# A trunk of two decoder layers: the selection of tokens built before the input's low parts, which GpSimd makes, and gate transposes moved into the first products

**Profile.** How to read it: one execution, slowest core, us unless ns; L and a number is a source line. 1 busy time by engine, 2 the same in 40 slices (tenths; PEclk the granted TensorE clock), 3 DMA queues, 4 the chain that set the end, 5 groups by cost and what they waited for, 6 DMA issues and landing times.

```text
span 1629.5 us, 19716 instructions
## 1 busy us (share of the span) xinstructions
PE 1585.8 (97%) x7997; PEld 892.0 (55%) x7997; DVE 384.0 (24%) x827; ACT 304.5 (19%) x608; POOL 69.1 (4%) x88
## 2 busy tenths in 40 slices
PE   8999999999999999999999999999999999998995
PEld 7878868574344454333348788585733333333331
DVE  2222221052222211222221232212622112122213
ACT  1022011131222211112120230121422111111211
POOL 2000020020000000000020000201100000000000
PEclk9999999999999999999999999999999999999998
DMA  9246444568999999999992363419799999999995
GB/s 347 88 172 242 143 146 157 199 230 331 420 421 421 421 412 415 422 421 417 413 391 103 145 243 130 148 59 351 278 417 421 421 421 422 421 420 421 420 413 238
DMA packets 114603, 509.96 MB, mean 313 GB/s; under 512 B 8514, under 2 KB 16836, under 8 KB 72020
## 3 DMA queue, kind: packets, MB, share of 16 engines
q1 hardware_dynamic: 113952, 508.59, 78.4%
q0 software_dynamic: 224, 0.12, 0.0%
q10 hardware_dynamic: 340, 0.02, 0.0%
HBM read 507.64 MB, written 1.05 MB: 312 GB/s over the span
## 4 chain that ended last, share of the span: by engine, by line
PE 86%; SPq 6%; DMA 5%; DVE 2%; issue 1%; ACT 1%; DVEq 0%; ACTq 0%
PE work L862 40%; PE work L1324 23%; PE work L1367 11%; SPq L638 6%; DMA arena<-in_w_up 4%; PE moe_sum L1256 4%; PE work L1215 4%; PE moe_sum L1194 1%; PE work L1350 1%; DMA ring<-in_w_xk 1%; PE work L1222 0%; PE work L918 0%; PE work L1027 0%; PE work L1050 0%; PE work L1062 0%
## 5 line engine op out<-in xcount | busy, mean ns | idle before, releaser
L1324 PE MATMUL work<-ring,arena 128*64 128x512 f32 x1456 | 335.8, 593 | 5.9 <-DMA ring<-in_w_up 5.9
L862 PE MATMUL work<-XT,ring 128*128 128x256 f32 (+1 forms) x1408 | 280.5, 360 | 1.3 <-DVE arena L1909 1.3
L862 PEld LDWEIGHTS work<-XT,ring 128*128 128x128 f32 x1408 | 247.6, 190 | 32.6 <-issue 3.0
L1324 PEld LDWEIGHTS work<-ring,arena 128*64 128x64 f32 x1456 | 107.4, 137 | 210.3 <-issue 200.6
L1367 PE MATMUL work<-ring,hidden 128*64 128x512 f32 x736 | 168.1, 598 | 2.1 <-DVE hidden L2119 2.1
L1324 PE MATMUL work<-arena 128*64 128x512 f32 x576 | 141.3, 593 | 5.1 <-DMA arena<-in_w_up 5.1
L2126 DVE TENSOR_TENSOR out_lo<-work,out_hi 128x512 fp32r<-128x512 f32 x128 | 88.5, 691 | 230.7 <-ACT out_hi L1643 230.7
L862 PE MATMUL work<-ring,arena 128*128 128x512 f32 (+1 forms) x336 | 140.4, 577 | 0.0
L2115 DVE SCALAR_TENSOR_TENSOR hidden<-hidden,slot_gate,work 128x256 f32<-128x256 f32 x64 | 30.7, 480 | 409.8 <-ACT hidden L1637 409.8
L1643 ACT CAST out_hi<-work 128x512 fp32r<-128x512 f32 x128 | 75.0, 586 | 236.5 <-PE work L1367 236.5
L1637 ACT ACTIVATE hidden<-work 128x256 f32<-128x256 f32 x64 | 24.6, 385 | 421.2 <-PE work L1324 421.2
(11 more groups left out here) (232 smaller groups left out, 1271.8 us busy)
## 6 DMA issues: line engine op xcount, KB each, us to landing
ring<-in_w_down SPq DMA_DIRECT2D x92, 1024.0 KB, 17.5
ring<-in_w_gate SPq DMA_DIRECT2D x90, 1024.0 KB, 17.6
ring<-in_w_up SPq DMA_DIRECT2D x90, 1024.0 KB, 19.4
arena<-in_w_down SPq DMA_DIRECT2D x36, 1024.0 KB, 18.1
arena<-in_w_gate SPq DMA_DIRECT2D x36, 1024.0 KB, 17.6
arena<-in_w_up SPq DMA_DIRECT2D x36, 1024.0 KB, 19.2
ring<-in_w_in SPq DMA_DIRECT2D x28, 1024.0 KB, 13.2
ring<-in_w_mix_out SPq DMA_DIRECT2D x8, 1024.0 KB, 12.4
```

The lines of the kernel that those rows point to most:

```text
L862: mm = pe.matmul(dst, a, b, start=(k == 0), stop=(k == len(pairs) - 1))
L1324: mm = pe.matmul(work[0][rows, :], gathered_pair(b, c, k)[:, rows], w, start=(c == 0), stop=(c == KC - 1))
```

**Starting point.**

- time, median of 3 runs: 1632.02 us (1630.7 to 1633.58)
- the profiled execution: 1631.27 us, span 1629.5 us
- TensorE busy: 1585.8 us (97%)
- VectorE, ScalarE, GpSimd busy: 384.0 us, 304.5 us, 69.1 us
- mean DMA rate: 313 GB/s; 419 to 422 GB/s over most of the expert stages
- chain that ended last: PE 86%, SPq 6%, DMA 5%, DVE 2%

**Reference program.**

```python
def route(x2, w_router, router_bias):
    scores = jax.nn.sigmoid((x2 @ w_router).astype(jnp.float32))
    sel = scores + router_bias.astype(jnp.float32)
    ...                      # the best 4 of 8 groups, by the sum of their two best scores
    _, idx = lax.top_k(jnp.where(expert_mask, sel, -jnp.inf), TOP_K)
    w = jnp.take_along_axis(scores, idx, axis=-1)
    w = w / jnp.sum(w, axis=-1, keepdims=True) * ROUTE_SCALE
    return jnp.sum(jax.nn.one_hot(idx, N_EXPERTS, dtype=jnp.float32) * w[..., None], axis=-2)

def experts(args):
    xt, gt = args
    hid = jax.nn.silu(jnp.einsum('btd,edf->btef', xt, w_gate)) * jnp.einsum('btd,edf->btef', xt, w_up)
    return jnp.einsum('btef,efd->btd', hid * gt[..., None], w_down)

shared = (jax.nn.silu(x @ ws_gate) * (x @ ws_up)) @ ws_down
x = layer_norm(DEEPNORM_ALPHA * x + routed + shared, ln3_g[l], ln3_b[l])
```

**Change tried.** GpSimd makes both low parts of the input, and VectorE builds the selection as soon as both are there and the positions are known. ScalarE rounds the second tile after the first activation of the shared expert. TensorE waits for each work bank of the first gather by itself, and these banks are taken in another order. The gates are finished and multiplied into the selection between VectorE's copies of the gather; the transposes of the gated selection move from after the gather's fifth chunk to the middle of the first pair's gate/up products.

```diff
--- before.py
+++ after.py
@@ -61,6 +61,7 @@
 BODY_PAIRS = 2 * BATCH
 BODIES = PAIRS // BODY_PAIRS
 FIRST_BANKS = (3, 1, 2)
+HEAD_BANKS = (3, 2, 1)
 RING_USES = 3 * BODY_PAIRS // UNITS
 PADDED = EXPERTS + 2 * BATCH
 MASKED = -1e30
@@ -814,6 +815,11 @@
                         root(which, t)
                         apply_norm(which, t)
                 for t in range(TT):
+                    pool.wait_ge(ln_applied, l * 3 + 3)
+                    pool.wait_ge(x_hi_ready, l * TT + (t + 1))
+                    pool.tensor_tensor(by_chunk(x_lo, t), in_chunks(X, t), by_chunk(x_hi, t).bitcast(F32),
+                                       ALU.subtract).then_inc(x_split_ready, 1)
+                for t in range(TT):
                     root(2, t)
                 if l < DEPTH - 1:
                     for t in range(TT):
@@ -1224,29 +1230,29 @@
                     mm.then_inc(gated_filled, 1)
 
 
-                for b in range(WORK):
-                    last = SETUP_USES + max(n for n in range(n_jobs) if n % WORK == b) // WORK + 1
-                    if last > seen.get(b, -1):
-                        pe.wait_ge(taken[b], l * BANK_USES[b] + last)
-                        seen[b] = last
+                wait_job(l, "router", 0)
                 pe.wait_ge(seeded, l * TT + TT)
                 pe.wait_ge(x_split_ready, l * TT + TT)
 
-                def gather_first(batch, between=None):
+                def gather_first(batch, banks, between=None):
 
                     pe.wait_ge(sel_ready, snap(pe, batch + (l + 1)))
                     for c in range(KC):
                         if c >= 3:
                             pe.wait_ge(gather_ready[(c - 3) % 2], snap(pe, batch * (KC // 2) + ((c - 3) // 2 + 1)))
-                        gather(c, FIRST_BANKS[c % 3])
+                        elif banks is HEAD_BANKS and c > 0:
+                            wait_job(l, "place" if c == 1 else "shared", c // 2)
+                        gather(c, banks[c % 3])
                         if c == 0 and between:
                             between()
-                        if c == 4:
+                        if c == 4 and banks is FIRST_BANKS:
                             pe.wait_ge(sel_gate_ready, snap(pe, batch + (l + 1)))
                             transpose_gated(0)
-                    pe.wait_ge(gated_ready, snap(pe, batch + 1))
-
-                gather_first(snap(pe, base * 2))
+                    if banks is FIRST_BANKS:
+                        pe.wait_ge(gated_ready, snap(pe, batch + 1))
+
+                gather_first(snap(pe, base * 2), HEAD_BANKS)
+                wait_job(l, "shared", 0)
 
                 def scatter(b, k, order):
 
@@ -1284,7 +1290,7 @@
                             scatter_straight(1, BATCH - 1, pairs)
                             scatter_crossed(1, BATCH - 1, pairs)
 
-                        gather_first(batch, finish_last)
+                        gather_first(batch, FIRST_BANKS, finish_last)
                     for q in range(BODY_PAIRS):
                         b, k = q // BATCH, q % BATCH
                         early = b == 0 or gathers_on(j)
@@ -1326,6 +1332,10 @@
                                                w, start=(c == 0), stop=(c == KC - 1))
                             if c % (KC // 2) == KC // 2 - 1:
                                 mm.then_inc(gate_up_done, 1)
+                            if leads and c == KC // 2 - 1:
+                                pe.wait_ge(gather_ready[0], (batch + b + 1) * (KC // 2))
+                                pe.wait_ge(sel_gate_ready, selections + 1)
+                                transpose_gated(3)
 
                         if l == DEPTH - 1 and j == 1:
                             add_shared(q // 4, q // 2 % 2, q % 2)
@@ -1592,15 +1602,14 @@
                 take(act.activation(score, w[:, 0:TT * P].rearrange("p (t e) -> p t e", t=TT)[:, :, 0:EXPERTS], ACT.Sigmoid),
                      l, "router")
                 for t in range(TT):
-                    if t == 1:
-                        act.wait_ge(ln_applied, l * 3 + 3)
-                        round_input(1)
-                        seed(1)
                     w = wait_filled(act, l, "shared", t)
                     act.activation(shared_act[:, :, t * P:(t + 1) * P], w[:, 0:2 * P].rearrange("p (m t) -> p m t", m=2),
                                    ACT.Silu).then_inc(shared_act_ready, 1)
                     if t == 0:
+                        act.wait_ge(ln_applied, l * 3 + 3)
+                        round_input(1)
                         seed(0)
+                        seed(1)
 
                 def take_gather(b, c, bank, count):
                     act.wait_ge(gather_filled[c % 2], count)
@@ -1611,12 +1620,14 @@
                     act.wait_ge(gated_filled, count)
                     act.copy(gated, work[bank][:, :].rearrange("p (k t) -> p k t", k=BATCH)).then_inc(gated_ready, 1)
 
-                def gather_first(batch):
+                def gather_first(batch, banks):
 
                     for c in range(0, KC, 2):
-                        take_gather(0, c, FIRST_BANKS[c % 3], snap(act, batch * (KC // 2) + (c // 2 + 1)))
-                        if c == 2:
+                        take_gather(0, c, banks[c % 3], snap(act, batch * (KC // 2) + (c // 2 + 1)))
+                        if c == 2 and banks is FIRST_BANKS:
                             take_gated(0, snap(act, batch + 1))
+                    if banks is HEAD_BANKS:
+                        take_gated(3, snap(act, batch + 1))
                     act.wait_ge(selT_ready, snap(act, batch + 1))
                     act.wait_ge(slot_gate_ready, snap(act, batch + 1))
 
@@ -1626,7 +1637,7 @@
                     halves = snap(act, body * (2 * BODY_PAIRS))
                     batch = snap(act, body * 2)
                     if j is None:
-                        gather_first(batch)
+                        gather_first(batch, FIRST_BANKS)
                     for q in range(BODY_PAIRS):
                         b, k = q // BATCH, q % BATCH
                         early = b == 0 or gathers_on(j)
@@ -1645,7 +1656,7 @@
                         if k == 2 and early:
                             take_gated(3, batch + (b + 2))
 
-                gather_first(snap(act, base * 2))
+                gather_first(snap(act, base * 2), HEAD_BANKS)
                 with act.Fori(0, LONG_BODIES - 1) as i:
                     expert_body(act.snap(base + i), 0)
                 if l < DEPTH - 1:
@@ -1973,14 +1984,7 @@
                 add_and_normalize(l, "xo", 1, between=lambda: tile_transposed(l, "xT2", 1, 0))
                 tile_transposed(l, "xT2", 1, 1)
 
-                def split(t):
-
-                    dve.wait_ge(x_hi_ready, l * TT + (t + 1))
-                    dve.tensor_tensor(by_chunk(x_lo, t), in_chunks(X, t), by_chunk(x_hi, t).bitcast(F32),
-                                      ALU.subtract).then_inc(x_split_ready, 1)
-
                 step(dve.memset(ones, 1.0))
-                split(0)
 
                 wait_taken(dve, l, "router")
                 bias = par[:, PAR_BIAS:PAR_BIAS + EXPERTS].unsqueeze(1).to_broadcast([P, TT, EXPERTS])
@@ -2024,14 +2028,12 @@
                 tell(dve.tensor_scalar(chosen, marked, TAKEN, None, ALU.is_equal), chosen_ready, l + 1)
                 settle()
 
-                split(1)
                 pos_t = pos[:, :, :].rearrange("p e t -> p t e")
+                step(dve.tensor_scalar(pos_t[:, :, 0:EXPERTS], chosen, -FAR, FAR, ALU.mult, ALU.add))
                 w = wait_filled(dve, l, "place")
-                then(dve.tensor_scalar(pos_t[:, :, 0:EXPERTS], chosen, -FAR, FAR, ALU.mult, ALU.add))
-                step(dve.tensor_tensor(pos_t[:, :, 0:EXPERTS], pos_t[:, :, 0:EXPERTS],
+                settle()
+                then(dve.tensor_tensor(pos_t[:, :, 0:EXPERTS], pos_t[:, :, 0:EXPERTS],
                                        w[:, 0:TT * EXPERTS].rearrange("p (t e) -> p t e", t=TT), ALU.add))
-                take(dve.tensor_reduce(busiest[:, 0:1], w[:, TT * EXPERTS:2 * TT * EXPERTS], AX_X, ALU.max), l, "place")
-                settle()
                 def build_sel(first):
 
                     dve.tensor_tensor(
@@ -2061,27 +2063,36 @@
                                     ).then_inc(gather_ready[1], 1)
 
                 dve.wait_ge(seeded, l * TT + TT)
+                dve.wait_ge(x_split_ready, l * TT + TT)
                 build_sel(slice(0, 2 * BATCH))
-                share(1)
+                take(dve.tensor_reduce(busiest[:, 0:1], w[:, TT * EXPERTS:2 * TT * EXPERTS], AX_X, ALU.max), l, "place")
                 step(dve.tensor_scalar(pos[:, EXPERTS:PADDED, :], pos[:, 0:2 * BATCH, :], -float(SLOTS), None, ALU.add))
                 then(dve.tensor_tensor(weight, score, chosen, ALU.mult))
                 then(dve.tensor_reduce(gate_sum[:, :], weight, AX_X, ALU.add))
                 then(dve.reciprocal(gate_sum[:, :], gate_sum[:, :]))
```

(31 more changed lines are left out.)

**Predicted.** TensorE was taken as the path in the expert stage's head, with the lead bounding layer 1. Layer 1's net 0.4 us and layer 0's 0.2 to 0.4 summed to 0.7 of 1632.0; forecast 1631.2 us, range 1629.0 to 1632.8.

**Effect.** Run time went up by 0.65%.

The changed kernel takes 1642.58 us (median of 5 runs, 1639.95 to 1644.03); the kernel before took 1631.4 us beside it (5 runs). The ratio is 1.0065, 95% interval 1.0055 to 1.0076: 0.65% slower. The profiled executions took 1642.26 us (span 1640.5) and 1631.27 us (span 1629.5), so the spans differ by 11.0 us.

A forecast was written before the change was run, and what follows sets the result against it.

The forecast's parts named there:

- The step that failed: Layer 1's head: with GpSimd splitting and banks awaited singly, the first gather starts near 1159.6 instead of 1160.84.
- The way to slower that was named: Each layer's selection waits for GpSimd's several times longer split; gather about 2 us later, 1636 us; slower had chance 0.06.
- the lead: Layer 1's first gate/up operand: second half issued at 1160.3, up to 5.5 us, lands near 1165.8; start moves about 0.9 us.
- the last shared product: Layer 1's head: the lead's issue waits for this product, which the change does not move.
- Layer 0's gain: Layer 0's gather: the gates' copy, 0.59 us on ScalarE, no longer holds back the next gather; 0.2 to 0.4 us.
- The transposes: Layer 1's head: 0.45 us, now run inside the gate/up products, leaving net 0.4 us of about 0.9.
- the gain of 0.7 us: Heads of both layers' expert stages: the summed gain, 0.7 us of 1632.0, inside the spread of the times.

**Why the prediction was wrong.**

**The cause.** The prediction said 1631.2 us, no change; the kernel took 1642.58. GpSimd's two subtractions per layer run while VectorE chooses the experts, and each time one of VectorE's operations stands still until GpSimd ends: 1.47 us for one of 0.29 us, 2.77 for one of 0.23. TensorE waits 3.03 us for the chosen experts in each layer, and then works at half its clock for 3 us or more. The variants ran beside the kernel before, which took 1632.38 us there. With the subtractions back on VectorE and the rest of the change kept, the kernel took 1633.07 us, ratio 1.0006; with the subtractions alone on GpSimd in the kernel before, 1639.98, ratio 1.005; with only the second subtraction delayed past the choice of experts, 1634.43, ratio 1.0014.

**The step that failed** is "the first gather should start near 1159.6 instead of 1160.84": it took GpSimd's work as free for VectorE and removed the second tile's subtraction, 2.02 us, from VectorE's path. The work left that path, but 3.72 us of standing still came onto it, ahead of the products that place the tokens, where TensorE has nothing else to do; layer 1's first gather started 3.54 us later, counted from the layer's own start, and not 1.2 us sooner. The trace of the kernel before held a hint that the prediction did not use: the same subtraction took VectorE 2.02 us for the second tile and 2.65 for the first, which began while GpSimd was still at the norm, in layer 0 until 352.12:

```profile
349.77 2.35 POOL L804 TENSOR_TENSOR X<-X,arena 128x1024 f32<-128x1024 f32 x1
```
```profile
351.28 2.65 DVE L1979 TENSOR_TENSOR x_lo<-X,x_hi 128x1024 fp32r<-128x1024 f32 x1
```

The Trainium skill, page "SBUF — State Buffer", section "SBUF: two separate sides", says that VectorE and GpSimd share a pair of ports as an exclusive lock for a whole instruction, when VectorE has two inputs in SBUF and GpSimd reads SBUF too, or when VectorE runs in a mode that uses both ports, so that "the other fully blocks". The trace agrees: the two long operations end within 0.2 us of GpSimd's ends (355.21 and 355.05; 360.70 and 360.62).

**The way to slower that was named** said that GpSimd's split takes several times as long and the selection waits for it, at 1636 us. The side was right and the mechanism wrong: GpSimd took 2.85 to 2.93 us where VectorE takes 2.02 to 2.65, and in the changed kernel the second low part was ready at 360.62, long before the selection began at 365.08. When the second subtraction was held back until after the choice, the selection did wait for it, 2.06 us, and yet the kernel stood only 2.05 us above the kernel before, not 11.2. The chance of 0.06 for slower was priced on the wrong thing.

**TensorE's clock was left out.** After 3.03 us of idling the granted clock was 0.50 (1.2 of 2.4 GHz), and the same sixteen products took 3.18 us instead of 1.95. Layer 1 lost it a second time after 1.99 us of waiting for the lead, the first pair's first weights. With TensorE given 2.9 us of useless products to do in its wait, VectorE's stall was unchanged, the clock stayed at 1.00, and the kernel took 1638.35 us instead of 1642.58. Each against the kernel before beside it, that is 6.0 us instead of 11.2: roughly 5 us are the clock's, and most of the rest is the idle time itself, 3.03 us per layer.

**What held.** The lead bounds layer 1's head: it was said to land up to 5.5 us after its issue, and did (issued at 1170.3, first product at 1175.94). But the last shared product, which the issue waits for and which was said not to move, ended 4.9 us later in its layer. With the subtractions on VectorE the lead took 7.1 us in the trace, and TensorE waited 2.32 us for it, so the shorter gather brought nothing. Layer 0's gain was put at 0.2 to 0.4 us: with the subtractions on VectorE gate/up started 0.61 us sooner and the down products 0.12 us later. The transposes were priced at 0.45 us, and interrupting the products with them cost about 0.73 (0.61 + 0.12). Without its GpSimd part the change stayed within the forecast 0.2% (1633.07 beside 1632.38 before), but the gain of 0.7 us did not show.

What stays open: the delayed variant is still 0.14% slower than the kernel before; how much of that is the first subtraction's 1.2 us and how much the later selection was not separated. The profiled execution with the subtractions on VectorE also reached layer 1 about 2.2 us later than the kernel before, after a nearly equal head of layer 0. Of this 1.69 us are TensorE's clock at the end of layer 0: the same 32 products took 8.86 us at a granted clock of 0.72 (836.3 to 842.3) instead of 7.17 at 1.00. Before, and with the subtractions on VectorE:

```profile
835.82 7.17 PE L862 MATMUL work<-memT,ring 128*128 128x256 f32 x32
```
```profile
836.37 8.86 PE L863 MATMUL work<-memT,ring 128*128 128x256 f32 x32
```

The delayed variant lost the same 1.69 us there, and the changed kernel, with both subtractions on GpSimd, lost nothing, so this is not a cost of GpSimd's work. Another 0.5 us were not followed up, and how often the clock falls there in executions without a trace is not shown.

**What to carry to other kernels.**

Work moved from VectorE to GpSimd is only free where VectorE is not on the path while GpSimd runs: lay GpSimd's interval over VectorE's timeline, and charge the first operation in it of a kind that stood still here (two inputs in SBUF, or one and constants) with waiting for GpSimd's end, and all that hangs on it with the delay. Look also whether the work was on VectorE's path at all: here the first subtraction hardly was, and its move gained 0.10 us and cost 1.18. Such a stall shows as an instruction of a size that is always short, once five to fourteen times as long, ending where GpSimd's ends; it counts as busy time of VectorE, and in the changed kernel no wait of VectorE names these subtractions. Where TensorE idles for some microseconds, read the granted clock of the products behind the gap, since the gap may be paid for a second time.

**What the runs showed of the hardware that was not expected.**

An operation of VectorE with one float32 input of 128x16 was held up by GpSimd like those with two (2.45 us instead of 0.17), while a reduction (0.29) and an addition with one input in a work bank, where TensorE's products land (0.29), ran beside GpSimd undisturbed. The reduction began only 0.11 us behind GpSimd's recorded start, sooner than any operation that stood still (0.24 us at the least), so it is the weaker case. The Trainium skill, page "VectorE: DVE Perf Modes", section "Mode 2×_2P — use both read ports for one tensor", names operations of a tensor with constants as those that may use both ports for one input, float32 too, which agrees with this row.

Idle time alone did not settle the clock. In the changed kernel 1.99 us of waiting for the lead were followed by a clock of 0.51, the eight products of the lead taking 3.63 us; with TensorE kept busy earlier, 2.00 us of the same waiting were followed by 1.94 us for the same products, and with the subtractions on VectorE 2.32 us were, too. The changed kernel had idled 3.03 us and run at half clock earlier in the same head; the other two had not. That is not all of it: at the end of layer 0 all six traces have the same wait of 1.50 us and the same products behind it, with no gap of 3 us ahead of it, and in three the granted clock stayed at 1.00 over the next 6 us (the kernel before, the changed one, and that with TensorE kept busy), in three it was 0.72. What decides between them is not shown. A single trace can so carry a loss of 1.4 to 1.7 us that has nothing to do with the change in question.
